# Two transformer blocks on one core: head sums of four tiles side by side, their roots spread and their halves exchanged by GpSimd's DMAs, and the last tiles' norm placed among the scores

## The chip, the cores and the metric

The kernel runs on one NeuronCore of a Trainium2 chip. TensorE (PE) multiplies matrices into PSUM, VectorE (DVE) and ScalarE (ACT) work element by element, GpSimd (POOL) and SyncE (SP) mostly issue DMAs; each has its own instruction queue and works through it in order. The metric is the device time of one execution in microseconds (us), smaller is better. All data are 32-bit floats. A program matmul of this type shows as two records in the trace, so counts in the trace are twice those of the code.

## The reference

Two blocks follow each other on 512 tokens of width 1024. The first has two layers and carries 256 context tokens along in its first layer (768 columns then, 512 later). What the change touches is the norm and the rotation of queries and keys, the same in all three layers:

```python
def q_heads(p_q, qg, n_heads, n_kv, rope):
    B, n, _ = p_q.shape
    q = rmsnorm(p_q.reshape(B, n, n_heads, HEAD_DIM), qg)
    if rope is not None:
        q = apply_rope(q, *rope)
...
def rmsnorm(x, g):
    y = x32 * lax.rsqrt(jnp.mean(x32 * x32, axis=-1, keepdims=True) + EPS)
...
    x1, x2 = x[..., :half], x[..., half:]
    return jnp.concatenate([x1 * c - x2 * s, x2 * c + x1 * s], axis=-1)
...
x = x + gt1 * latent_mixer(...)          # global attention, window attention, convolution, gated
x = x + gt2 * expert_choice_ffn(...)     # 16 experts, each takes its best tokens
...
# second block: banded attention and dilated attention, gates, output product
```

A head has 64 features, so each token needs one mean of squares per head, and in the rotation each half of 32 features meets the other.

## The kernel before

Activations are kept with features on partitions and tokens along the free axis. A tile is 128 features, that is two heads, by 768 or 512 tokens. `PLAN` holds one list of jobs for each layer (0 and 1 are the first block's, 2 is the second block). Every engine walks the same list and does its own part of each job, so this list sets the order on all of them; semaphores order them against each other.

A layer begins with the projections. `qk` makes one tile of queries or keys on TensorE (`product`, L1076), 10 tiles in layers 0 and 1 and 13 in layer 2. ScalarE squares it out of PSUM (`squares`), VectorE copies it out of PSUM to its place (L2396) and so frees one of three PSUM slots that the projections take in turn. Then comes `hs`, the head sum: TensorE multiplies the squares by a 128 x 128 matrix with a block of ones for each head (L1341). So the sum of a head stands in all 64 rows of that head, ready for use. ScalarE takes the square root (`root`), VectorE inverts it (L2404) and scales the tile with it and a gain (L2406). `swap` is four DMAs on ScalarE's queue (L1983), which bring each half of 32 features to where the other half is; `rot` is three VectorE operations with sine and cosine (L2416 to L2418). `pipelined` writes these jobs one or two tiles behind the projection that they belong to. `v` makes the values (L1204).

Then the scores. A unit is one block of 128 queries for two heads. `S` is the score product (L1355); VectorE takes it out of PSUM with mask and row maximum (L2582), ScalarE does the exponential, TensorE turns the result in steps `T` (L1367) of up to two key tiles into two PSUM banks used alternately, and the banks are copied out by ScalarE (even steps, L2079) and VectorE (odd steps, L2606). `V` is the product with the values (L1401), `side` are pieces of the convolution's projection between them (L1141). `attention_order` writes this order. Score 0 needs the rotated tile `qa3` and all before it; only the rotation of the last tile `qb3` stands behind score 1.

After the attention come gates, branches, output product, the router and the experts, whose weights stream from HBM.

GpSimd loads parameters, clears the rows in which the experts' outputs are added (L1810), and later gathers and adds rows by index.

Of the kernel before, what the change touches and what calls it, by code (L numbers as in the profile page):

```python
# [14 lines left out]
ALU = mybir.AluOpType  # L15
# [3 lines left out]
P = 128  # L19
D = 1024  # L20
KD = D // P
# [79 lines left out]
def program(nc, x, c, ctx_in, c_ctx, w_ada, b_ada, g_mix, g_ffn, w_in, qg_a, kg_a, qg_b, kg_b, sink_b, conv_w,  # L101
            w_branch, w_out, w_router, w_e_gate, w_e_up, w_e_down, norm_gain_2, w_in_2, q_norm_a_2, k_norm_a_2,
            sinks_a_2, q_norm_b_2, k_norm_b_2, w_out_2, consts, out):
    with ExitStack() as stack:
# [58 lines left out]
        roots = [rs, pr[:, 1, :]]  # L163
        squares = [sq, pr[:, 2, :]]
        turn_terms = [[b.rearrange("p (c f) -> p c f", c=2) for b in (pr[:, 0, 0:NX], merged[:, 4 * NT:4 * NT + NX])]] * 2
        turn_terms.append([pr[:, 0, 0:NX].rearrange("p (c f) -> p c f", c=2), pr[:, 0:2, NX:NT]])
# [198 lines left out]
        def pipelined(l, jobs):  # L365

            order, sums, rots, swaps = [], [], [], []
            for j in jobs:
                order.append(j)
                if swaps:  # L370
                    order.append(("swap",) + swaps.pop(0))
                while len(rots) > 1:
                    order.append(rots.pop(0))
                if sums:
                    t = sums.pop(0)
                    order.append(("hs",) + t)
                    rots.append(("rot",) + t)
                    swaps.append(t)
                if j[0] == "qk":
                    sums.append(j[1:])  # L380
            order += [("swap",) + t for t in swaps] + rots
            for t in sums:
                order += [("hs",) + t, ("swap",) + t, ("rot",) + t]
            return order
# [63 lines left out]
        def plan_layer(l):  # L448
# [14 lines left out]
            first = pipelined(l, first)  # L463
            if l == 1:
                first.insert(1, ("nc", l))
            attention, last = attention_order(l), first.pop()
            assert last == last_rot(l, 1)
            attention.insert(attention.index(("S", l, 1)) + 1, last)
# [4 lines left out]
        def plan_second():  # L473
# [3 lines left out]
            return pipelined(2, first) + attention_order(2) + [("wt", 2, m, t) for m in range(4) for t in range(NX // P)]  # L477
# [37 lines left out]
        qn_ready = event("head_normed", of("hs"))  # L515
        q_ready = event("head_rotated", of("rot"))
        s_swapped = [sem(f"head_halves_swapped{n}") for n in range(2)]
        rots = of("rot")
        rot_number = {j[1:]: n for n, j in enumerate(rots)}
# [418 lines left out]

        def halves(w):
            return [(0, 512)] + ([(512, w)] if w > 512 else [])  # L940

        def qk_dest(l, name):
# [3 lines left out]
            return {"ka": k2a, "qa": q2a, "kb": k2b, "qb": q2b}[name[:2]][:, int(name[2:] or 0), :]  # L946

# [48 lines left out]
        def _(pe):  # L996
# [131 lines left out]
            def run(j):  # L1128
# [67 lines left out]
                elif kind == "v":  # L1196
# [3 lines left out]
                    n, nt = (P, 6) if l < 2 else (P, 4) if j[2] == 0 else (CH, 4)  # L1200
                    b = begin(j)
# [132 lines left out]
                elif kind == "hs":  # L1334
# [3 lines left out]
                    need(qsq_ready, ("qk",) + j[1:])  # L1338
# [5 lines left out]
                elif kind in ("swap", "rot"):  # L1344
# [421 lines left out]
        def _(pool):  # L1766
# [35 lines left out]

            load_params(pool, 1)
            pool.memset(clear, 0.0).then_inc(s_clear, 1)
            pool.dma_start(wr[:, :, :], w_router[0].rearrange("(k p) e -> p k e", p=P)).then_inc(s_router, 16)
            pool.wait_ge(s_clear, 1)
            pool.wait_ge(q_ready.sem, q_ready.at["rot", 0, "ka"])
            for t in range(NT // P):
                st, r = ("x", t * P) if t < NX // P else ("c", t * P - NX)
                pool.dma_start(sums[st][r:r + P, :], clear).then_inc(s_zeroed, 16)  # L1810
            for l in range(DEPTH):
                if l == 1:
                    pool.wait_ge(oT_ready.sem, oT_ready.at["O", 1, 2 * TILES[1] - 1])
# [27 lines left out]
                else:  # L1841
                    for i in range(1, ROUNDS):
                        pool.wait_ge(piece_full.sem, piece_full.at["in", i - 1, KD - 1])
                        fetch_rows(1, i, (0, 1))

# [1018 lines left out]
```

## Time and profile before

| | us |
|---|---|
| median of 3 runs | 3043.05 |
| lowest and highest | 3042.87, 3044.59 |
| the profiled execution | 3041.93 |
| its span, first to last instruction | 3039.8 |
| TensorE busy | 2926.5 |
| VectorE busy | 1115.6 |
| ScalarE busy | 622.8 |
| GpSimd busy | 78.3 |

Spans of the trace count from the first instruction; the 2.1 us between the profiled execution's time and its span lie outside the trace. The chain of waits follows the last instruction back to what released it, step by step; 87% of it is TensorE. An idle engine costs nothing unless this chain runs through what it waits for.

### The profile page before, as it was taken

Reading aid. Unit: us, or ns where it says so; the run is one execution under the profiler, and the core shown is the slowest. Engines: PE = TensorE matmul, PEld = TensorE weight load, DVE = VectorE, ACT = ScalarE, POOL = GpSimd, SP = SyncE. Lnnn points to the kernel's source line nnn. Section 1 sums busy time; section 2 is a strip of 40 time slices with the busy share of each in tenths; the row PEclk is TensorE's granted clock in tenths of the full one; section 3 lists DMA queues with packets and bytes.
Section 4 is the critical chain, followed back from the end, with each engine's and each line's share of the span. In section 5 each row is a group of like instructions: output and inputs, shape, how many; then the busy total and the mean of one; then the engine's idle time right before and its main releaser. Section 6 shows DMA issues by size and latency. Waiting matters only on the chain.

```text
span 3039.8 us, 33448 instructions
## 1 busy us (share of the span) xinstructions
PE 2926.5 (96%) x13265; PEld 1464.3 (48%) x13265; DVE 1115.6 (37%) x1678; ACT 622.8 (20%) x1157; POOL 78.3 (3%) x92
## 2 busy tenths in 40 slices
PE   7999999999999999999999999999979998999999
PEld 4565655555555222222234655677433333334547
DVE  4764546566614000000147554334121110138352
ACT  3145530000002110101022453111011101021161
POOL 1000000000000001102000000000000000000000
PEclk9999999999999999999999999999989999999999
DMA  8230013443523899999971201223489999974300
GB/s 256 66 94 15 15 38 129 174 165 125 165 78 111 355 374 396 368 401 349 364 208 38 80 28 30 74 83 90 180 337 417 418 418 418 418 227 114 83 1 28
DMA packets 252321, 587.50 MB, mean 193 GB/s; under 512 B 64280, under 2 KB 143912, under 8 KB 231048
## 3 DMA queue, kind: packets, MB, share of 16 engines
q1 hardware_dynamic: 237072, 554.02, 49.4%
q0 software_dynamic: 7680, 22.62, 2.5%
q10 hardware_dynamic: 7416, 8.71, 1.2%
q8 instruction: 108, 1.77, 0.2%
q14 instruction: 45, 0.37, 0.0%
HBM read 561.44 MB, written 15.21 MB: 190 GB/s over the span
## 4 chain that ended last, share of the span: by engine, by line
PE 87%; DMA 7%; DVE 3%; issue 1%; ACT 1%; SPq 1%; ACTq 0%; DVEq 0%; POOL 0%; POOLq 0%
PE ps L1076 26%; PE ps L1527 10%; PE ps L1651 7%; PE ps L1539 5%; PE ps L1141 5%; PE ps L1096 5%; PE ps L1191 5%; PE ps L1367 3%; PE ps L1355 3%; PE ps L1401 3%; PE ps L1204 2%; PE ps L1588 2%; PE ps L1165 2%; DMA ring<-in_w_e_up 1%; DMA ring<-in_w_e_down 1%; PE ps L1341 1%
## 5 line engine op out<-in xcount | busy, mean ns | idle before, releaser
L1076 PE MATMUL ps<-hT,ring 128*128 128x512 f32 (+1 forms) x1696 | 604.5, 514 | 3.5 <-ACT hT L1889 3.4
L1076 PEld LDWEIGHTS ps<-hT,ring 128*128 128x128 f32 x1696 | 321.9, 191 | 276.0 <-issue 251.9
L1527 PE MATMUL ps<-ring,hT 128*64 128x512 f32 x992 | 235.9, 605 | 3.0 <-DMA ring<-in_w_e_up 3.0
L1141 PE MATMUL ps<-hT,ring 128*128 128x512 f32 (+1 forms) x448 | 181.5, 533 | 0.7 <-DVEq L1874 0.7
L1651 PE MATMUL ps<-ring,hT 128*64 128x512 f32 x640 | 157.6, 602 | 17.4 <-DMA ring<-in_w_e_down 10.0
L1889 ACT ACTIVATE prob<-prob,nms 128x768 f32<-128x768 f32 (+5 forms) x224 | 159.2, 711 | 14.9 <-DVE nms L2582 4.5
L1191 PE MATMUL ps<-merged,ring 128*128 128x512 f32 (+1 forms) x384 | 142.7, 526 | 3.1 <-issue 3.1
L1367 PE MATMUL ps<-con,prob 128*128 128x128 f32 x872 | 140.1, 283 | 3.5 <-DVE merged L2606 1.6
L1076 PE MATMUL ps<-obuf,ring 128*128 128x512 f32 (+1 forms) x384 | 142.1, 523 | 0.0
L1367 PEld LDWEIGHTS ps<-con,prob 128*128 128x128 f32 x872 | 96.4, 140 | 91.8 <-issue 78.8
L1889 ACT ACTIVATE prob<-ps 128x768 f32<-128x768 f32 (+2 forms) x55 | 36.7, 667 | 490.7 <-PE ps L1076 418.9
L2732 DVE TENSOR_TENSOR qbuf<-qbuf,ps 128x1536 f32<-128x1536 f32 x8 | 14.0, 1754 | 335.1 <-ACT qbuf L1889 335.1
L1527 PEld LDWEIGHTS ps<-ring,hT 128*64 128x64 f32 x992 | 63.4, 137 | 145.3 <-issue 144.5
L1539 PE MATMUL ps<-ring,hT 128*32 128x512 f32 x992 | 121.1, 598 | 0.5 <-ACT hT L1889 0.5
L2794 DVE SCALAR_TENSOR_TENSOR xT<-ps,mod,xT 128x512 f32<-128x512 f32 x40 | 30.0, 751 | 245.2 <-PE ps L1588 244.6
L2079 ACT COPY merged<-ps 128x512 f32<-128x512 f32 (+1 forms) x128 | 71.5, 559 | 169.7 <-PE ps L1367 129.8
L1191 PEld LDWEIGHTS ps<-merged,ring 128*128 128x128 f32 x384 | 71.2, 190 | 70.5 <-issue 67.4
L1651 PE MATMUL ps<-obuf,hT 128*64 128x512 f32 x232 | 99.2, 603 | 5.1 <-DMA vbuf<-in_w_e_down 3.5
L1355 PE MATMUL ps<-kbuf,obuf 64*128 64x256 f32 (+2 forms) x576 | 100.9, 464 | 3.0 <-DVEq L1874 1.0
L1076 PEld LDWEIGHTS ps<-obuf,ring 128*128 128x128 f32 x384 | 72.4, 190 | 62.8 <-issue 59.5
L2582 DVE CUSTOM_DVE_ANT_0 prob<-ps,zero 128x768 f32<-128x768 f32 (+1 forms) x80 | 68.1, 851 | 88.6 <-PE ps L1355 81.0
L1651 PEld LDWEIGHTS ps<-ring,hT 128*64 128x64 f32 x640 | 49.6, 138 | 105.1 <-issue 104.4
(368 smaller groups left out, 3675.1 us busy)
## 6 DMA issues: line engine op xcount, KB each, us to landing
ring<-in_w_e_gate SPq DMA_DIRECT2D x79, 1024.0 KB, 15.4
ring<-in_w_e_up SPq DMA_DIRECT2D x65, 1024.0 KB, 14.4
ring<-in_w_e_down SPq DMA_DIRECT2D x60, 1024.0 KB, 13.5
ring<-in_w_in SPq DMA_DIRECT2D x49, 1024.0 KB, 6.1
ring<-in_w_ada SPq DMA_DIRECT2D x48, 1024.0 KB, 6.7
merged<-in_w_e_up SPq DMA_DIRECT2D x25, 1024.0 KB, 14.8
merged<-in_w_e_down SPq DMA_DIRECT2D x19, 1024.0 KB, 12.6
merged<-in_w_e_gate SPq DMA_DIRECT2D x18, 1024.0 KB, 16.0
```

Of the source, the lines that this page charges most:

```text
L1076: mm = pe.matmul(ps[:, b + a:b + e], lhs[:, k, :], rhs[:, k, a:e], start=k == 0, stop=k == nk - 1)
L1096: mm = pe.matmul(ps[:, bank:bank + HALF], lhs[:, k, :], rhs[:, k, :], start=first and k == 0, stop=k == 3, skip_group_check=not first)
L1141: mm = pe.matmul(ps[:, BANK[SIDE]:BANK[SIDE] + hi - lo], ring3(slot)[:, k, m % 2 * P:(m % 2 + 1) * P], h3[:, k, lo:hi], start=k == 0, stop ...
L1191: mm = pe.matmul(ps[:, b:b + e - a], w[:, k, :], m3[:, k, a:e], start=k == 0, stop=k == KD - 1)
L1355: mm = pe.matmul(ps[:, b[a] + c0:b[a] + c0 + w], q[r, u["g"], u["q0"]:u["q0"] + P], k[r, u["kj"], k0:k0 + w], start=True, stop=True)
L1367: mm = pe.transpose(ps[:, o:o + P], scored(j[1], j[2], a, u)[:, m * P:(m + 1) * P], ident)
L1401: mm = pe.matmul(out_, v(tiles[m], col), exp_, start=m == 0, stop=m == len(tiles) - 1, tile_position=(0, a * HD))
L1527: mm = pe.matmul(ps[e * CX:(e + 1) * CX, b + h * 512:b + (h + 1) * 512], lhs, second_weights(slot_of[sub], e, h), start=k == 0, stop=k == ...
L1539: mm = pe.matmul(ps[q:q + CC, b + 1024:b + 1536], lhs, second_weights(slot_of[k % 2], e, h), start=k == 0, stop=k == KD - 1, tile_position ...
L1651: mm = pe.matmul(to, lhs[:, k - 1 + j, s0:s0 + CX], second_weights(own[e], j, h), start=k + j == 1, stop=k + j == KD, tile_position=(0, e ...
L1889: return sc.activation(o, i, f, **kw)
L2079: A.do(sc.copy(*turned_to(j)), tb_done[r], j)
```

## The change

The narrow matrix has 32 columns, 16 of each head, and `tile_position=(0, 32 * r)` puts the product of tile r of a quad in PSUM rows 32r to 32r+31. So four tiles of squares (`squares` has four places now) give one PSUM tile, of which ScalarE takes one root and VectorE one inverse (`inv`). `spread` brings the inverse roots back from 32 rows to 128, one DMA for each tile of the quad, in which each row is read four times; they go to `merged` (to `qbuf` for the last quad of layers 0 and 1, to `obuf` in layer 2). `nrm` scales each tile. `swap` exchanges halves for the whole quad: four DMAs for each run of tiles that lie side by side. Both kinds of DMA are issued from GpSimd's queue, in `spread_and_swap`. `rot` is as before, in full width.

`pipelined` now collects four tiles, and does one stage behind each later projection: sum and inverse, then the four scales, then the four rotations. Quads in layer 0: ka, kb, qa0, qa1; qa2, qa3, qb0, qb1; qb2, qb3. In layer 1 the first is qa0, qa1, ka, kb. In layer 2 there are three of four tiles and one of one. In layers 0 and 1 the jobs of the last quad go among the scores, together with the rotations of qb0 and qb1: behind score 1 these two rotations and the last quad's inverse and spread, behind score 3 its scales and its swap, behind score 5 its rotations.

```diff
+            for a, e in halves(NT):
+                for r, t in enumerate(quads[j]):
+                    if width(*t) >= e:
+                        mm = pe.matmul(ps[32 * r:32 * (r + 1), b + a:b + e], con[:, C_HEAD + HD - 16:C_HEAD + HD + 16],
+                                       squares[r][:, a:e], start=True, stop=True, tile_position=(0, 32 * r))
-            for a, e in halves(width(*j[1:])):
-                mm = pe.matmul(ps[:, b + a:b + e], con[:, C_HEAD:C_HEAD + P], squares[hs_number[j] % 2][:, a:e],
-                               start=True, stop=True)
...
+                made += 1
+                if made % 4 == 0 or made == len(tiles):
+                    n = (made - 1) // 4
+                    quad = tiles[4 * n:made]
+                    sums = [("hs", l, n), ("inv", l, n), ("spread", l, n)]
+                    normed = [("nrm",) + t for t in quad] + [("swap", l, n)]
+                    rots = [("rot",) + t for t in quad]
+                    if made == len(tiles) and l < 2:
+                        (rots_before,), = waiting
+                        waiting = [[rots_before[:2] + sums[:1]]]
+                        late = [rots_before[2:] + sums[1:], normed, rots]
...
+            for n, jobs in enumerate(late):
+                at = attention.index(("S", l, 2 * n + 1)) + 1
+                attention[at:at] = jobs
...
+            def spread_and_swap(quad):
+                pool.wait_ge(inverted.sem, inverted.at[quad])
...
+                for r, t in enumerate(quads[quad]):
+                    w = width(*t)
+                    root_rows = bass.AP(sqrs, 32 * r * 2 * NT + col, [[2 * NT, 32], [0, P // 32], [1, w]])
+                    pool.dma_start(inverse_of(quad)[:, r, 0:w], root_rows).then_inc(s_spread, 16)
+                pool.wait_ge(qn_ready.sem, qn_ready.at[("nrm",) + quads[quad][-1]])
...
+                for a, e in kinds(quad):
+                    tiles = tiles_from(*quads[quad][a], e - a)
+                    for r in range(0, P, HD // 2):
+                        to, at = slice(r, r + HD // 2), r + HD // 2 if r % HD == 0 else r - HD // 2
+                        pool.dma_start(exchange_of(quad)[to, a:e, :], tiles[at:at + HD // 2]).then_inc(s_swapped, 16)
...
             pool.wait_ge(s_clear, 1)
+            spread_and_swap(hs_of[0][0])
             pool.wait_ge(q_ready.sem, q_ready.at["rot", 0, "ka"])
...
+            for quad in hs_of[0][1:]:
+                spread_and_swap(quad)
```

VectorE's queue in layer 0 from the second half of score 1 to the copy of the turned scores. Line 2582 is the score's mask and maximum, 2416 to 2418 a rotation, 2606 the copy. Before:

```order
L2582 ISA prob,nms<-ps,zero 128x768
L2582 ISA nms 128x1
L2416 TENSOR_TENSOR merged<-merged,con 128x512
L2417 TENSOR_TENSOR obuf<-obuf,con 128x512
L2418 TENSOR_TENSOR obuf<-obuf,merged 128x512
L2606 COPY merged<-ps 128x4x128
```

And now, with 2671 for the score, 2505 to 2507 for a rotation, 2489 for the inverse and 2695 for the copy:

```order
L2671 ISA prob,nms<-ps,zero 128x768
L2671 ISA nms 128x1
L2505 TENSOR_TENSOR merged<-merged,con 128x512
L2506 TENSOR_TENSOR obuf<-obuf,con 128x512
L2507 TENSOR_TENSOR obuf<-obuf,merged 128x512
L2505 TENSOR_TENSOR merged<-merged,con 128x512
L2506 TENSOR_TENSOR obuf<-obuf,con 128x512
L2507 TENSOR_TENSOR obuf<-obuf,merged 128x512
L2489 RECIPROCAL sq_rs<-sq_rs 64x512
L2489 RECIPROCAL sq_rs<-sq_rs 64x256
L2695 COPY merged<-ps 128x4x128
```

One rotation has become two, and the inverse of the last quad stands between them and the copy.

TensorE's queue in layer 0 from tile qb2 to the first values. Line 1076 is a projection, 1341 a head sum, 1204 the values. Before:

```order
L1076 MATMUL ps<-hT,ring 128x512 x8
L1076 MATMUL ps<-hT,ring 128x256 x8
L1341 MATMUL ps<-prob,con 128x512
L1341 MATMUL ps<-prob,con 128x256
L1076 MATMUL ps<-hT,ring 128x512 x8
L1076 MATMUL ps<-hT,ring 128x256 x8
L1341 MATMUL ps<-sq_rs,con 128x512
L1341 MATMUL ps<-sq_rs,con 128x256
L1204 MATMUL ps<-ring,hT 128x128 x48
```

And now, with 1131, 1400 and 1261 for the same:

```order
L1131 MATMUL ps<-hT,ring 128x512 x8
L1131 MATMUL ps<-hT,ring 128x256 x8
L1400 MATMUL ps<-prob,con 32x512 x4
L1400 MATMUL ps<-prob,con 32x256 x4
L1131 MATMUL ps<-hT,ring 128x512 x8
L1131 MATMUL ps<-hT,ring 128x256 x8
L1261 MATMUL ps<-ring,hT 128x128 x48
```

The sums of qa2, qa3, qb0 and qb1 stand together behind qb2, and none stands behind qb3.

## Rows read from the trace of the kernel before

**Rows 1.** The page: the span and TensorE's busy time, share and instructions.
```profile
span 3039.8 us, 33448 instructions
...
PE 2926.5 (96%) x13265; PEld 1464.3 (48%) x13265; DVE 1115.6 (37%) x1678; ACT 622.8 (20%) x1157; POOL 78.3 (3%) x92
```

**Rows 2.** Chain of waits, layer 0: start, length in us, what (records).
```profile
170.01 1.29 PE ps L1341 x4
...
207.72 0.44 PE ps L1367 x4
...
209.60 0.58 PE ps L1367 x4
```

**Rows 3.** Chain of waits, layer 1: a sum, a projection tile, a value tile.
```profile
1646.38 0.86 PE ps L1341 x2
1647.23 6.87 PE ps L1076 x16
...
1670.41 10.72 PE ps L1204 x96
```

**Rows 4.** TensorE's timeline, layer 0: start, length, instructions, [idle before, releaser].
```profile
192.18 1.56 PE L1355 MATMUL ps<-kbuf,obuf 64*128 64x512 f32 x8
194.42 0.63 PE L1367 MATMUL ps<-con,prob 128*128 128x128 f32 x4 [0.68 <-DVE merged L2606]
...
214.79 1.51 PE L1401 MATMUL ps<-merged,vbuf 128*64 128x256 f32 x12
216.24 0.66 PE L1367 MATMUL ps<-con,prob 128*128 128x128 f32 x4
```

**Rows 5.** VectorE's timeline, layer 0, behind score 1 and behind score 5.
```profile
190.65 0.08 DVE L2582 DVE_READ_ACCUMULATOR2_ANT nms<- 128x1 f32 x1
191.40 0.69 DVE L2416 TENSOR_TENSOR merged<-merged,con 128x512 f32<-128x512 f32 x1 [0.67 <-DMA merged<-obuf]
...
193.58 0.69 DVE L2606 COPY merged<-ps 128x512 f32<-128x512 f32 x1
...
213.89 0.08 DVE L2582 DVE_READ_ACCUMULATOR2_ANT nms<- 128x1 f32 x1
214.47 0.69 DVE L2606 COPY merged<-ps 128x512 f32<-128x512 f32 x1 [0.50 <-PE ps L1367]
```

**Rows 6.** TensorE's timeline: the modulation product in four column groups.
```profile
24.30 3.66 PE L1217 MATMUL ps<-ring,silc 128*32 128x256 f32 x64
```

**Rows 7.** TensorE's timeline, second block: score 1.
```profile
2879.42 0.49 PE L1355 MATMUL ps<-kbuf,qbuf 64*128 64x128 f32 x4 [0.82 <-DVEq L1874]
```

**Rows 8.** VectorE's timeline, layer 1: inverses of 256 and 512 columns, a scale.
```profile
1594.33 1.75 DVE L2369 RECIPROCAL sq_rs<-sq_rs 128x256 f32<-128x256 f32 x1
...
1631.75 1.02 DVE L2406 SCALAR_TENSOR_TENSOR kbuf<-kbuf,pv,sq_rs 128x768 f32<-128x768 f32 x1
...
1645.80 3.35 DVE L2404 RECIPROCAL sq_rs<-sq_rs 128x512 f32<-128x512 f32 x1 [0.39 <-ACT sq_rs L1889]
```

**Rows 9.** GpSimd's issues at L1810, their landings, and those of ScalarE's swaps (L1983).
```profile
93.22 2.13 POOL L1810 DMA_DIRECT2D expert_sums_x<-qbuf  x4 [78.60 <-DVE kbuf L2418]
...
DMA to landing us min/median/max: 3.0/5.2/7.3
...
DMA to landing us min/median/max: 1.9/2.0/6.6
```

**Rows 10.** Windows: us, busy us (records) of each engine, granted clock, DMA share, GB/s.
```profile
28.00:30.00 2.00, 0.00 (x0) 1.00 1.04 406
30.00:32.00 2.00, 1.86 (x3) 0.55 1.01 401
32.00:34.00 2.00, 2.00 (x15) 0.60 1.04 414
...
180.00:190.00 10.00, 8.03 (x45) 4.83 (x44) 5.79 (x11) 4.39 (x7) 0.00 (x0) 1.00 0.69 210
...
1640.00:1680.00 40.00, 40.00 (x159) 23.05 (x158) 36.58 (x32) 5.82 (x9) 0.00 (x0) 1.00 0.14 34
```

More of the change, by code:

```diff
@@ L162, in program @@
         cond = pr[0:2 * KD, 2, 0:P]
[L163 to L166, printed above, removed]
+        roots = [rs, sq]
+        squares = [pr[:, r, :] for r in range(4)]
+        by_tile = merged[:].rearrange("p (r t) -> p r t", t=NT)
+        inverse_roots = [by_tile[:, 0:4, :]] * 2 + [obuf[:, 0:4 * NX].rearrange("p (r t) -> p r t", t=NX)]
+        turn_terms = [by_tile[:, 4:8, 0:NX]] * 2 + [obuf[:, 4 * NX:8 * NX].rearrange("p (r t) -> p r t", t=NX)]
         rsn = pr[:, 3, 0:NX]
@@ L365, in pipelined @@
         def pipelined(l, jobs):
-            order, sums, rots, swaps = [], [], [], []
+            tiles = [j[1:] for j in jobs if j[0] == "qk"]
+            order, waiting, made = [], [], 0
             for j in jobs:
                 order.append(j)
[L370 to L384, printed above, removed]
+                for stages in waiting:
+                    order += stages.pop(0)
+                waiting = [stages for stages in waiting if stages]
+                if j[0] != "qk":
+                    continue
+                made += 1
[9 more added lines that the diff above has]
+                        late = [rots_before[2:] + sums[1:], normed, rots]
+                    else:
+                        waiting.append([sums, normed, rots])
+            assert not waiting
+            return order, late if l < 2 else []
         SHORT = ("rb", "rr", "lg")
@@ L476, in plan_second @@
             first += [("v", 2, 1), ("v", 2, 2)] + [("silg", 2, d) for d in range(4)]
-            return pipelined(2, first) + attention_order(2) + [("wt", 2, m, t) for m in range(4) for t in range(NX // P)]
+            return pipelined(2, first)[0] + attention_order(2) + [("wt", 2, m, t) for m in range(4) for t in range(NX // P)]
         SEVEN = ("p1", "p6", "p5", "p7", "p2", "p4", "p3")
@@ L937, in width, with summed @@
             return NT if l == 0 or (l == 1 and name in ("ka", "kb")) else NX
+        def summed(quad):
+            wide = [r for r, t in enumerate(quads[quad]) if width(*t) == NT]
+            return [(slice(0, 32 * len(quads[quad])), 0, NX)] + ([(slice(32 * wide[0], 32 * (wide[-1] + 1)), NX, NT)] if wide else [])
         def halves(w):
@@ L1844, in _ @@
                         fetch_rows(1, i, (0, 1))
+            for quad in hs_of[2]:
+                spread_and_swap(quad)
         class Engine:
@@ L2362, in run @@
                 kind, l = j[0], j[1]
-                w = width(l, j[2] if kind in ("qk", "hs") else "")
+                w = width(l, j[2] if kind in ("qk", "nrm") else "")
                 if kind == "ns":
@@ L2400, in run @@
                             V.do(v.tensor_tensor(h3[:, d, 0:NX], m3[:, d, 0:NX], rsn, ALU.mult), h_ready, (2, "mix", d, 0))
-                elif kind == "hs":
-                    V.need(rms_ready, j)
-                    root = roots[hs_number[j] % 2]
-                    V.do(v.reciprocal(root[:, 0:w], root[:, 0:w]))
+                elif kind == "inv":
+                    quad = ("hs",) + j[1:]
+                    V.need(rms_ready, quad)
+                    root, parts = roots[hs_number[quad] % 2], summed(quad)
+                    for r, a, e in parts:
+                        ins = v.reciprocal(root[r, a:e], root[r, a:e])
+                        if a == parts[-1][1]:
+                            V.do(ins, inverted, quad)
+                        else:
+                            V.do(ins)
+                elif kind == "nrm":
+                    dve.wait_ge(s_spread, spread_at[quad_of[j[1:]]])
```

109 lines of the change are left out of this document (74 added, 35 removed).

## The prediction

> **What bounds the kernel now.** I read the page first: TensorE is busy 2926.5 of 3039.8 us [rows 1], so only what shortens TensorE's queue, or opens a gap in it, changes the time. Then the chain of waits in order of time over the three stretches where query and key tiles are made (about 41 to 183, 1585 to 1693 and 2701 to 2850 us). There it runs through TensorE alone: a projection tile, a head sum, the next tile. So each head sum costs its full length: 1.29 us for a tile of 768 tokens [rows 2], 0.86 us for one of 512 [rows 3]. Last I read the timelines of TensorE and VectorE behind the first scores, where the change puts work. There TensorE already waits for VectorE's copy of turned scores: 0.68 us at 194.42 [rows 4, 5]. VectorE has time to spare among the projections, little among the scores.
>
> **The head sums (gain).** Before there are 10 sums of 1.29 us in the first layer, 8 of 0.86 and 2 of 1.29 in the second, 13 of 0.86 in the second block: 12.90 + 9.46 + 11.18 us. Now each group of up to four tiles is one quad of narrow products in four column groups. The trace has this form once, in the modulation product: 32 program matmuls (two records each) of 256 columns take 3.66 us [rows 6], or 0.46 us for each four, and one alone of this width takes 0.43 (1.29 less 0.86). So four cost what one costs. I count 1.29 for each of the three quads of layer 0 and the first of layer 1, 0.86 for the other six: 3.87 + 3.01 + 3.44. The gains are 9.03, 6.45 and 7.74, together 23.2 us. A single or double tile in a quad costs as much as four.
>
> Entering and leaving a split array costs something: a turn of four 128-column transposes takes 0.44 us behind a full-array product but 0.58 behind the split value product [rows 2]. That is 0.15 us a change. Ten quads have 20 changes: +3.0 us (bounds 0 and 3.0). The Trainium skill, TensorEngine Tiling (Array Packing), Key Properties, says that changing the tiling mode drains TensorE; by that rule, the trace agrees. Left out, the sum would be 3.0 us lower.
>
> **Swaps off ScalarE, the last rotation off the start of the second block's scores.** ScalarE's queue was not what TensorE waited for among the projections: nothing there. In block 2 the last rotation now runs before the scores, so VectorE takes the first scores at once and the 0.82 us wait at 2879.42 [rows 7] goes: -0.8 us.
>
> **Work put behind score 1 of layers 0 and 1 (loss).** Before, VectorE does three operations of 0.69 us there, from 191.40, and its copy of the turned scores starts at 193.58 [rows 5]. Now it does two rotations (six operations at a pace of 0.73: 4.4 us) and inverts the last quad: 3.35 + 1.75 us for 512 and 256 columns [rows 8]. Half the partitions are used; I take the full price, since each instruction walks the same columns. Its queue was free of scores at 190.73. So 190.9 + 4.4 + 5.2 = 200.4, and the copy ends at 201.1. TensorE's next turn, at 194.42 before, waits for this copy because it uses its bank: it now starts at 201.25, 6.8 us later. In layer 1 the quad is 512 wide, 1.75 us less: 5.1 us. ScalarE, free of the swap DMAs, is ready earlier there, which gains nothing, as VectorE ends last. Sum +11.9 us. Behind the stall TensorE is full again [rows 4], so none of it is caught up.
>
> **Behind score 3**: two scale steps, 2 x 1.05 us at 768 columns [rows 8], less at 512. The copy behind them is used by a turn 2.6 us later, so they are covered, if the spread roots have landed: inverted at 200.4, needed at 208 or so. The last two DMAs have 7.6 us; GpSimd's landed in 3.0 to 7.3 us [rows 9]. Nothing counted, and up to 2 us a layer if not.
>
> **Behind score 5**: two rotations, 4.4 us, between 213.97 and the copy at 214.47, whose bank TensorE turns into at 216.24 [rows 4, 5]. 214.1 + 4.4 + 0.7 + 0.15 = 219.35: +3.1 us, in both layers: +6.2.
>
> **The clock.** After 2.2 us without a product, at 30.1 us, the granted clock of the next 4 us was 0.55 and 0.60 [rows 10]: most of it at the lower of the two levels, 1.2 instead of 2.4 GHz. 4 us at 0.575 lose 1.7 us. The stalls behind score 1 leave TensorE idle 8 and 6 us. I take one fall each: +3.4 us (bounds 0, and 6.8 if the 3.1 us gaps bring a fall too).
>
> **The front of layer 1.** A quad now goes root, inversion, four spread DMAs, four scale steps, exchange DMAs, rotations, all in VectorE's order, ahead of copies that free the projections' three PSUM slots. The worst is layer 1, whose tiles take 6.87 us [rows 3]. From the present times less the removed sums: the first quad's sum ends at 1628.6, its root and inversion (1.9 and 5.2) at 1635.8. Then 4 issues of 0.53 [rows 9] and a landing x behind the last; 3.7 for the scale steps; 12 issues (5.9 from first to last) and x; 8.7 for four rotations; 0.8 for the next copy: 1656.6 + 2x. TensorE wants this slot at 1663.8: slack for x up to 3.6 us. The second quad follows the same way (inversion 3.4, 4 and 4 issues, two rotations): its key rotation ends at 1671.6 + 4x, wanted at 1687.1: x up to 3.9. The last issue of a swap on ScalarE's queue landed in 2.0 us in the median, 6.6 at most; GpSimd's six cleared rows of 512 KB in 3.0, 5.2, 7.3 [rows 9]. Here DMAs move 64 to 393 KB, between the two: x = 3 to 4, +0.5 us (bounds 0 and 13.7, at 7.3). Layer 0 has 10.32 us a tile and block 2 has more tiles behind its quads; by the same walk both keep over 4 us at x = 3, and I count nothing. The Trainium skill, DMA: Bandwidth & Descriptors, Anatomy of one DMA, gives about 2.0 us plus the bytes over 436 GB/s for a GpSimd DMA, an estimate of 2.9 us for 393 KB; no run here shows it yet, and with it the half microsecond would be nothing. GpSimd's other work waits behind these groups: clearing the expert sums, issued at 93.22 before [rows 9], comes some 30 us later; who waits for it is VectorE at the first convolution step, deep in the scores of layer 0. Its gathers come after the attention. So neither is on the path.
>
> **Sum.** -23.2 + 3.0 - 0.8 + 11.9 + 6.2 + 3.4 + 0.5 = +1.0 us on the profiled execution's 3041.93 us: 3042.9. The median of the runs is 1.1 us above that one, so 3044.0.
>
> **Rivals.**
> *The stalls are cheaper* (faster). If the clock does not fall and changes of the array's split cost nothing, 6.4 us go: 3037.6; if the inversion on 64 partitions takes half, another 4.3 us: 3033. For it: the gaps of up to 1 us at the scores' start leave the granted clock at 1.00 from 180 to 190 [rows 10]. Against it: the two new gaps are six to eight microseconds long, and rows 2 show the 0.15 us.
> *GpSimd's transfers land late* (slower). The mechanism is in the front of layer 1: VectorE stands in its queue before a rotation, behind it the copy that frees a slot. It decides from x = 3.6 us. At 5.2 us, the median of GpSimd's rows, the second quad's rotation ends at 1692.4, 5.3 us late: 3048.8 with the same sum; at 7.3 us 13.7 us late: 3057. For it: the only GpSimd transfers of this kind in the trace. Against it: they are larger and write to HBM, and the DMA engines' busy share is 0.14 in this stretch [rows 10]. The Trainium skill, DMA: Bandwidth & Descriptors, Issuing engine by pattern, calls the sync and scalar path generally faster; that speaks for this rival.
> *The narrow products don't run side by side.* Then the quads cost 33.5 us and the time is 3067. Against it: rows 6, the same form with four different moving operands.
>
> **Chances.** The forecast's case 0.58, cheaper stalls 0.16, late transfers 0.23, no concurrency 0.03. About 0.2% (6.1 us) is what a measurement of this kernel tells from no change, so faster is below 3037 and slower above 3049. From the cases: faster 0.15 (the cheaper stalls, nearly all), slower 0.27 (late transfers for the larger part, no concurrency, and the forecast's case with a fall of the clock at all four gaps and late scale steps), same 0.58. The range for 8 in 10 goes from 3035 to 3054.
>
> **What would show it.** Head sums: ten places of 0.9 to 1.3 us, 10 to 13 us in all. TensorE's waits: a gap of 7.5 to 8 us behind score 2 of layer 0 and 6 in layer 1, both on VectorE's copy of turned scores; 3 us two turns behind score 5; granted clock near 0.5 behind the first two. Wrong would be: VectorE waiting for DMAs ahead of a scale step or rotation at the front of layer 1, a value tile that starts late, or gaps in block 2. If the gaps behind score 1 are much shorter, the inversion was cheaper than I took it.

## The result, and the profile after the change

| | before | after |
|---|---|---|
| median of the runs, us | 3043.45 (7 runs) | 3057.02 (7 runs) |
| lowest and highest | 3042.87, 3044.59 | 3051.62, 3061.28 |
| the profiled execution | 3041.93 | 3060.48 |

The ratio is 1.0046, 95% interval 1.0036 to 1.0056: 0.46% slower, 13.6 us. The forecast was 3044.0, the range ended at 3054. The profiled execution is 18.5 us longer than that of before, and 3.5 us above the changed kernel's own median; the account below is made from it.

The page of the changed kernel, which answers to [rows 1], with its waits of the turns (L1426) and scores (L1414):

```profile
span 3058.3 us, 33312 instructions
...
PE 2920.7 (96%) x13265; PEld 1454.8 (48%) x13265; DVE 1026.2 (34%) x1659; ACT 606.4 (20%) x1138; POOL 131.3 (4%) x193
...
PE 80%; DMA 10%; DVE 6%; issue 1%; POOL 1%; ACT 1%; SPq 1%; DVEq 0%; ACTq 0%; POOLq 0%
...
L1426 PE MATMUL ps<-con,prob 128*128 128x128 f32 x872 | 142.1, 286 | 21.3 <-DVE merged L2695 20.5
...
L1414 PE MATMUL ps<-kbuf,obuf 64*128 64x256 f32 (+2 forms) x576 | 104.8, 479 | 6.8 <-DVE obuf L2507 6.7
```

The same three lines of the page of before:

```profile
PE 87%; DMA 7%; DVE 3%; issue 1%; ACT 1%; SPq 1%; ACTq 0%; DVEq 0%; POOL 0%; POOLq 0%
...
L1367 PE MATMUL ps<-con,prob 128*128 128x128 f32 x872 | 140.1, 283 | 3.5 <-DVE merged L2606 1.6
...
L1355 PE MATMUL ps<-kbuf,obuf 64*128 64x256 f32 (+2 forms) x576 | 100.9, 464 | 3.0 <-DVEq L1874 1.0
```

TensorE is busy only 5.8 us less, though the head sums lost far more: other products have become slower. The chain now runs for 6% through VectorE and 10% through DMAs, where it was 3% and 7%. TensorE waits 20.5 us for VectorE's copy of turned scores, 1.6 before, and 6.7 us for a rotation.

The head sums. TensorE's timeline from one quad to the next, in layer 0 (768 columns) and in the second block (512):

```profile
94.82 1.50 PE L1400 MATMUL ps<-prob,con 128*32 128x512 f32 x16
96.25 41.55 PE L1131 MATMUL ps<-hT,ring 128*128 128x512 f32 x128
137.73 1.50 PE L1400 MATMUL ps<-prob,con 128*32 128x512 f32 x16
...
2775.05 1.06 PE L1400 MATMUL ps<-prob,con 128*32 128x512 f32 x8
2776.05 27.73 PE L1131 MATMUL ps<-hT,ring 128*128 128x512 f32 x64
2803.71 1.06 PE L1400 MATMUL ps<-prob,con 128*32 128x512 f32 x8
```

From its start to the start of the next product a quad takes 1.43 us (768) or 1.00 (512), where one full sum took 1.29 or 0.86 [rows 2, 3]. That is not its whole price, because the products next to it take longer too. From one quad of 512 to the next it is 28.66 us, and four projection tiles of 6.87 us [rows 3] lie between them: 1.2 us are left for the quad. For 768 columns the last experiment below gives 1.63. So four sums cost what one costs and about 0.3 us more for entering and leaving the split array, as predicted. By these prices the ten quads (four of 768, six of 512) take 13.7 us in place of 33.5.

The scores of layer 0, which answer to [rows 4]. S is the score product L1414, T the turns L1426, L1196 a side product:

```profile
175.28 2.82 PE L1414 MATMUL ps<-kbuf,obuf 64*128 64x512 f32 x8 [2.49 <-DVE obuf L2507]
...
185.23 1.56 PE L1414 MATMUL ps<-kbuf,obuf 64*128 64x512 f32 x8
194.74 1.09 PE L1426 MATMUL ps<-con,prob 128*128 128x128 f32 x4 [7.95 <-DVE merged L2695]
195.62 3.62 PE L1196 MATMUL ps<-hT,ring 128*128 128x512 f32 x4
...
202.13 1.88 PE L1196 MATMUL ps<-hT,ring 128*128 128x512 f32 x4
...
221.80 0.66 PE L1426 MATMUL ps<-con,prob 128*128 128x128 f32 x4 [2.91 <-DVE merged L2695]
```

VectorE's queue ahead of that 7.95 us wait, which answers to [rows 5]:

```profile
188.02 0.69 DVE L2507 TENSOR_TENSOR obuf<-obuf,merged 128x512 f32<-128x512 f32 x1
188.75 5.12 DVE L2489 RECIPROCAL sq_rs<-sq_rs 64x512 f32<-64x512 f32 x2
193.90 0.69 DVE L2695 COPY merged<-ps 128x512 f32<-128x512 f32 x1
```

Two rotations, then the inversion at full price on 64 partitions, then the copy, as the prediction had it: a gap of 7.5 to 8 us, read 7.95. In layer 1 it is 6.20 (predicted 6), behind score 5 it is 2.91 and 2.92. But the first score itself waits 2.49 us for a rotation, and the same eight records take 2.82 us there and 1.56 at 185.23, the side product 3.62 and 1.88. Windows show why: us, busy us of TensorE (records), granted clock, DMA share, GB/s:

```profile
175.00:183.00 8.00, 7.57 (x26) 0.79 1.10 357
183.00:205.00 22.00, 14.05 (x62) 0.77 0.48 135
215.00:225.00 10.00, 7.09 (x43) 0.91 0.00 0
225.00:240.00 15.00, 15.00 (x79) 0.95 0.01 2
1693.00:1710.00 17.00, 12.83 (x65) 0.80 0.87 269
```

Behind each idle stretch some products ran at the lower of the two levels, 1.2 in place of 2.4 GHz. That happens three times in each of layers 0 and 1: at the first score, behind score 1 and behind score 5. What it costs shows from the first to the thirteenth score of layer 0, in the changed kernel, in the experiment that halves the bytes of the spreads, and in the one that takes the front apart:

```profile
175.28:262.16 86.88, 75.85 (x409) 44.35 (x409) 52.31 (x87) 39.09 (x73) 3.25 (x6) 0.90 0.24 73
...
174.05:259.42 85.37, 73.96 (x409) 43.59 (x409) 52.31 (x87) 40.29 (x74) 3.25 (x6) 0.94 0.26 78
...
173.66:244.68 71.02, 70.27 (x409) 41.94 (x409) 49.29 (x88) 40.29 (x74) 2.15 (x4) 1.00 0.26 84
```

The second and third numbers are the length of the stretch and TensorE's busy time in it, for the same 409 records.

The fronts. VectorE's timeline in layer 0 and layer 1; L2497 is the first scale step of a quad, L2505 its first rotation:

```profile
157.48 4.18 DVE L2497 SCALAR_TENSOR_TENSOR obuf<-obuf,pv,merged 128x768 f32<-128x768 f32 x4 [5.81 <-DMA merged<-sq_rs]
170.90 0.69 DVE L2505 TENSOR_TENSOR merged<-merged,con 128x512 f32<-128x512 f32 x1 [9.24 <-DMA merged<-obuf]
...
1653.92 1.54 DVE L2497 SCALAR_TENSOR_TENSOR obuf<-obuf,pv,merged 128x512 f32<-128x512 f32 x2 [8.30 <-DMA merged<-sq_rs]
1665.28 0.69 DVE L2505 TENSOR_TENSOR merged<-merged,con 128x512 f32<-128x512 f32 x1 [6.98 <-DMA merged<-kbuf]
...
1687.27 3.12 DVE L2497 SCALAR_TENSOR_TENSOR obuf<-obuf,pv,merged 128x512 f32<-128x512 f32 x4 [7.45 <-DMA merged<-sq_rs]
1697.55 0.69 DVE L2505 TENSOR_TENSOR merged<-merged,con 128x512 f32<-128x512 f32 x1 [7.17 <-DMA merged<-obuf]
```

These are the waits that the prediction named as the sign of late transfers. The spread DMAs of GpSimd by size, with us to landing, and what TensorE has of it: the first values of layer 1, its first score, and a gate tile of the second block:

```profile
merged<-sq_rs POOLq DMA_DIRECT2D x10, 384.0 KB, 7.0
obuf<-sq_rs POOLq DMA_DIRECT2D x13, 256.0 KB, 5.2
```

```profile
1674.89 5.37 PE L1261 MATMUL ps<-ring,hT 128*128 128x128 f32 x46 [2.07 <-DVEq L1958]
...
1701.92 2.93 PE L1414 MATMUL ps<-kbuf,obuf 64*128 64x512 f32 x8 [4.17 <-DVE obuf L2507]
...
2885.24 8.80 PE L1131 MATMUL ps<-hT,ring 128*128 128x512 f32 x16 [2.21 <-DVEq L1958]
```

A projection of 16 records takes 7.03 us at full clock, here 8.80.

### The profile page after: what moved, and what is told of

Read it like the earlier page. It is cut to its first block, busy times and chain, and to the rows that moved or that the text cites. A ratio compares the mean times of both kernels' runs of the same rounds, so it can differ in the third digit from the quotient of the medians.

```text
span 3058.3 us, 33312 instructions
## 1 busy us (share of the span) xinstructions
PE 2920.7 (96%) x13265; PEld 1454.8 (48%) x13265; DVE 1026.2 (34%) x1659; ACT 606.4 (20%) x1138; POOL 131.3 (4%) x193
## 4 chain that ended last, share of the span: by engine, by line
PE 80%; DMA 10%; DVE 6%; issue 1%; POOL 1%; ACT 1%; SPq 1%; DVEq 0%; ACTq 0%; POOLq 0%
PE ps L1131 23%; PE ps L1586 10%; PE ps L1710 7%; PE ps L1196 5%; PE ps L1598 5%; PE ps L1151 5%; PE ps L1246 5%; PE ps L1414 4%; PE ps L1426 3%; PE ps L1460 3%; PE ps L1220 2%; PE ps L1647 2%; DMA ring<-in_w_e_up 1%; DMA ring<-in_w_e_down 1%; DVE sq_rs L2489 1%
## 5 line engine op out<-in xcount | busy, mean ns | idle before, releaser
L1131 PEld LDWEIGHTS ps<-hT,ring 128*128 128x128 f32 x1696 | 321.7, 191 | 279.6 <-issue 254.3
L1196 PE MATMUL ps<-hT,ring 128*128 128x512 f32 (+1 forms) x448 | 188.1, 549 | 0.7 <-DVEq L1958 0.7
L1973 ACT ACTIVATE prob<-ps 128x768 f32<-128x768 f32 (+2 forms) x70 | 46.9, 670 | 639.7 <-PE ps L1131 501.1
L1973 ACT ACTIVATE prob<-prob,nms 128x768 f32<-128x768 f32 (+5 forms) x224 | 159.2, 711 | 23.9 <-DVE nms L2671 14.1
L1426 PE MATMUL ps<-con,prob 128*128 128x128 f32 x872 | 142.1, 286 | 21.3 <-DVE merged L2695 20.5
L1426 PEld LDWEIGHTS ps<-con,prob 128*128 128x128 f32 x872 | 97.9, 142 | 111.5 <-issue 93.6
L1414 PE MATMUL ps<-kbuf,obuf 64*128 64x256 f32 (+2 forms) x576 | 104.8, 479 | 6.8 <-DVE obuf L2507 6.7
L1196 PEld LDWEIGHTS ps<-hT,ring 128*128 128x128 f32 x448 | 80.1, 197 | 45.8 <-issue 42.9
```

The costliest lines, as they stand in the source:

```text
L1131: mm = pe.matmul(ps[:, b + a:b + e], lhs[:, k, :], rhs[:, k, a:e], start=k == 0, stop=k == nk - 1)
L1196: mm = pe.matmul(ps[:, BANK[SIDE]:BANK[SIDE] + hi - lo], ring3(slot)[:, k, m % 2 * P:(m % 2 + 1) * P], h3[:, k, lo:hi], start=k == 0, stop ...
L1414: mm = pe.matmul(ps[:, b[a] + c0:b[a] + c0 + w], q[r, u["g"], u["q0"]:u["q0"] + P], k[r, u["kj"], k0:k0 + w], start=True, stop=True)
L1426: mm = pe.transpose(ps[:, o:o + P], scored(j[1], j[2], a, u)[:, m * P:(m + 1) * P], ident)
L1973: return sc.activation(o, i, f, **kw)
```

## The experiments

Medians are of the runs named; the kernel before ran beside each at 3042.9 to 3043.3. Edits are to the changed kernel unless said otherwise.

**The inverse of the last quad early.** It now fills a wait of VectorE for swap DMAs ahead of the scores.

```diff
-                        waiting = [[rots_before[:2] + sums[:1]]]
-                        late = [rots_before[2:] + sums[1:], normed, rots]
+                        waiting = [[sums + rots_before[:2]]]
+                        late = [rots_before[2:], normed, rots]
```

> Only the inverse and spread of the last quad of layers 0 and 1 move: from behind score 1 to ahead of the rotations of qa2 and qa3, where VectorE stood idle for 9.2 us (layer 0) and 7 us (layer 1) waiting for swap DMAs. Theory VectorE's queue (the wait behind score 1 is the length of what stands ahead of the copy of turned scores): the gap of 7.95 us in layer 0 shrinks by 5.1 to about 2.8, that of 6.20 us in layer 1 by 3.4 to about 2.8; the gaps behind score 5 (2.91, 2.92) stay. 8.6 us less, 3057 -> 3048, a little less still if a shorter gap lets the clock stay up (to 3045). Theory late transfers (what costs the time is that GpSimd's DMAs land late): the gaps behind score 1 stay, 3057. Theory clock only (the falls come from the start of the scores, not from the gap behind score 1): 3048, and the clock behind the gap as low as before.

3046.48 us (3042.24 to 3049.98, 11 runs). TensorE's timeline in layers 0 and 1:

```profile
189.19 0.63 PE L1426 MATMUL ps<-con,prob 128*128 128x128 f32 x4 [2.80 <-DVE merged L2695]
213.99 0.66 PE L1426 MATMUL ps<-con,prob 128*128 128x128 f32 x4 [2.91 <-DVE merged L2695]
...
1707.88 0.63 PE L1426 MATMUL ps<-con,prob 128*128 128x128 f32 x4 [2.79 <-DVE merged L2695]
```

The gaps are 2.80 and 2.79, as the theory of VectorE's queue had them, and 10.5 us went by the medians, 8.6 of them gap. The rest fits the clock: the granted clock from 183 to 205 us is 1.00, where it was 0.77. This is against both rivals: late transfers would have left the gaps and 3057, and the third theory, whose 3048 the time alone does not exclude, would have left the clock low.

**All late work taken apart.** One rotation or scale step ahead of a score, behind the copy of the step before.

```diff
-            for n, jobs in enumerate(late):
-                at = attention.index(("S", l, 2 * n + 1)) + 1
-                attention[at:at] = jobs
+            before_qb, normed, rots = late
+            placed = {2: before_qb[:1], 3: before_qb[1:2], 4: before_qb[2:] + normed[:1], 5: normed[1:], 7: rots[:1], 8: rots[1:]}
+            for s, jobs in placed.items():
+                at = attention.index(("S", l, s))
+                attention[at:at] = jobs
```

> The inverse early as in e1, and the rest of the late work of layers 0 and 1 taken apart: one rotation or scale step just ahead of each of scores 2, 3, 4, 5, 7 and 8, behind the copy of turned scores of the step before, where VectorE idles 3 us per score. Theory VectorE's queue: all four gaps go back to those of the kernel before (0.7 and 0.4 us): 7.3 + 2.9 + 5.8 + 2.9 = 18.9 us less, and 3 to 4 us of slow clock behind them: 3057 -> 3035 (3033 to 3038), below the kernel before by some 8 us. Theory late transfers: VectorE waits for a DMA ahead of scale steps wherever they stand, and at most half of it is won: 3047. What stays in both: the late first score in both layers and the 2.2 us gap ahead of the second block's scores.

3032.82 us (6 runs), 0.9964 of before (0.9952 to 0.9976). No wait of 0.6 us or more is left in layers 0 and 1 behind the first score. So the places of the late work cost the changed kernel 24.2 us, gaps and clock together, which is more than the 13.6 us that it lost.

**The same, with the inverse left behind score 1.** As the second, but the first edit is not made and the inverse stays alone behind score 1.

> As e2, but the inverse stays behind score 1, alone: the rotations are taken apart, the inverse is not. Theory VectorE's queue: the gap behind score 1 is 7.95 - 4.4 = 3.6 us in layer 0 and 6.20 - 4.4 = 1.8 in layer 1, the gaps behind score 5 are gone: 8.8 + 5.8 = 14.6 us less, 3057 -> 3042 (a little lower if the clock falls less). With e2 it gives the price of an inversion on 64 partitions in TensorE's time: 3.6 + 1.8 less the 1.1 of before = 4.3 us if it costs as much as one on 128, about 0 if half. Theory late transfers: as e2, no difference between the two.

3038.11 us (3033.84 to 3044.64, 11 runs).

```profile
191.10 1.09 PE L1430 MATMUL ps<-con,prob 128*128 128x128 f32 x4 [3.62 <-DVE merged L2699]
...
1707.93 0.63 PE L1430 MATMUL ps<-con,prob 128*128 128x128 f32 x4 [1.85 <-DVE merged L2699]
```

Gaps of 3.62 and 1.85 us, expected 3.6 and 1.8. The inversion on 64 partitions costs what one on 128 does. By the medians it is 5.3 us of TensorE's time, where 4.3 were expected; the runs of this version lie 10.8 us apart.

**The swaps issued by ScalarE.** The same DMAs, at the same jobs, on ScalarE's queue.

```diff
+                elif kind == "swap":
+                    quad = ("hs",) + j[1:]
+                    A.need(qn_ready, ("nrm",) + quads[quad][-1])
...
-                        pool.dma_start(exchange_of(quad)[to, a:e, :], tiles[at:at + HD // 2]).then_inc(s_swapped, 16)
+                            act.dma_start(exchange_of(quad)[to, a:e, :], tiles[at:at + HD // 2]).then_inc(s_swapped, 16)
```

> Only the queue changes that issues the swap DMAs of all quads: ScalarE's as in the kernel before, in place of GpSimd's; the spread DMAs stay with GpSimd. Theory GpSimd's queue (its DMAs land late because of who issues them): the swaps land 1 to 2 us behind their last issue as before; first scores of layers 0 and 1 and the value tile on time, block 2's gap gone: 1.5 + 2.1 + 3.2 + 2.2 us and some slow clock, 3057 -> 3046 to 3048. Theory transfer (the DMAs take long because 0.5 to 1.6 MB go from SBUF to SBUF at once at some 200 GB/s, whoever issues): landings and gaps as they are, 3055 to 3058, and slower if ScalarE, waiting in its queue for the scale steps, is late with squares and value copies.

3077.53 us (4 runs). Landings of the swaps, first in the changed kernel, then here, and a new wait here:

```profile
DMA to landing us min/median/max: 1.8/2.7/9.2
```

```profile
DMA to landing us min/median/max: 1.9/2.3/8.3
...
210.03 0.84 PE L1426 MATMUL ps<-con,prob 128*128 128x128 f32 x4 [3.61 <-ACT merged L2164]
```

From the last scale step of layer 1's second quad to its first rotation VectorE waits 7.11 us here, 7.17 in the changed kernel. So the queue is not what makes them late, and my second theory stands. The time was outside its 3055 to 3058, on the side that it had named: 20 us slower, because ScalarE stands ahead of its swaps waiting for scale steps, with other work behind. The trace shows 13 us of new waits: for its copies of turned scores 3.61 us in layer 0 and 3.10 in layer 1, for its squares 1.85 and 0.95 ahead of two quads, and 5.72 in place of 2.21 ahead of a gate tile. The other 7 us I did not trace. With this order of jobs, the swaps of whole quads don't fit into ScalarE's queue.

**Half the bytes in the spreads.** Each spread DMA brings only half of the columns.

```diff
-                    w = width(*t)
+                    w = width(*t) if quad[1] < 2 and quad[2] == 2 else width(*t) // 2
```

> Leaves work out: each spread DMA brings only the first half of the columns, except those of the last quad of layers 0 and 1, so the scale steps use old numbers in the other half. Same count of DMAs, same queue, half the bytes. Theory transfer (time by bytes): in the changed kernel the first issue of a spread to the first scale step takes 7.5 us for 1.0 MB, 9.4 for 1.3 and 10.6 for 1.6, that is 1.3 us and 5.9 us per MB; halved it is 4.4, 5.2 and 5.9 us. Scale steps, swaps and rotations come 3 to 5 us sooner, so the late values and first score of layer 1, the 1.5 us of layer 0 and the gap of block 2 shrink or go: 3057 -> 3046 to 3050. Theory fixed latency (GpSimd's queue and the number of DMAs): the times stay, 3057.

3045.91 us (10 runs), 11.1 less. VectorE's first scale steps in layer 0 come at 110.26 and 152.95 us in place of 114.87 and 157.48; the landing's median is 2.9 us and was 5.7:

```profile
110.26 2.07 DVE L2497 SCALAR_TENSOR_TENSOR kbuf<-kbuf,pv,merged 128x768 f32<-128x768 f32 x2 [1.25 <-DMA merged<-sq_rs]
...
DMA to landing us min/median/max: 2.5/2.9/6.1
```

The first group takes 5.8 us from the first issue (104.5), 10.6 in the changed kernel (104.30 to 114.87); the fit gave 5.9. The first score of layer 0 is on time (1.02 us of wait, as before), that of layer 1 waits 2.71 in place of 4.17, and no gate tile waits. So the time to landing goes with the bytes of the group; the count of DMAs and their queue were the same. The gaps behind scores 1 and 5 are as they were (7.96, 2.91, 6.17, 2.92).

**The front taken apart too.** On top of the second experiment:

```diff
-                        waiting = [[sums + rots_before[:2]]]
+                        waiting = [[sums + rots_before[:1]]]
...
-                        waiting.append([sums, normed, rots])
+                        waiting.append([sums, normed, rots] if l != 1 or n else [sums, normed, [], rots])
...
-                    if first_of_branch(l, j[2]):
-                        need(q_ready, last_rot(l, u["br"]))
+                    if l < 2 and j[2] < 4:
+                        need(q_ready, ("rot", l, ("ka" if l == 0 else "kb", "qa1", "qa2", "qa3")[j[2]]))
```

> On top of e2: in layers 0 and 1 the rotation of qa3 also stands among the scores, ahead of score 1, with qb0 and qb1 ahead of scores 2 and 3, and the first scores wait only for their own query tile; in layer 1 the rotations of the first quad stand one projection tile later, so that the copy which frees a PSUM slot is ahead of them. Theory (the landing of spread and swap is waited for twice ahead of the first score, and VectorE's order turns it into TensorE's wait): e2's wait of 2.83 us ahead of layer 0's first score goes to 0.6 to 1.0, the 2.10 us ahead of layer 1's values to 0, the 4.43 us ahead of its first score to about 2, with the slow products behind them (2.93 in place of 1.56 us and 3.21 in place of 1.98): 3033 -> 3024 (3022 to 3027). If the landing itself were what TensorE waits for, wherever the rotations stand, nothing: 3033.

3020.74 us (5 runs), 0.9929 of before (0.9915 to 0.9942). TensorE's first scores:

```profile
173.66 1.56 PE L1419 MATMUL ps<-kbuf,obuf 64*128 64x512 f32 x8 [1.02 <-ACTq L1963]
...
1680.53 1.56 PE L1419 MATMUL ps<-kbuf,obuf 64*128 64x512 f32 x8 [0.98 <-issue]
```

12.1 us less than in the second experiment, expected 9 (the range ended at 3022). Both waits are those of the kernel before, and the products run at 1.56 us. The DMAs are the same; moved is what stands behind them in VectorE's queue, and the first scores wait only for the tiles that they use.

**The second block taken apart, alone.** Rotations ahead of scores 4, 6, 8, 10 and 13.

> The changed kernel with one edit, in the second block alone: the four rotations of its third quad and the rotation of qb3 move from ahead of the scores to single places ahead of scores 4, 6, 8, 10 and 13 (the first 16 scores use none of these tiles); the scale step of qb3 stands ahead of score 5. Theory VectorE's queue behind late swaps: the gap of 2.21 us at 2885.24, where TensorE waits for a PSUM slot of the gate tiles, and the slow clock behind it (8.80 in place of 7.03 us for the same 16 records) go, 4.0 us: 3057 -> 3053. Against it: VectorE idles only 1.4 to 2.1 us per score in this block, a rotation takes 2.2; if the mask and maximum of a score come late, up to 0.8 us for each of five come back: no change, 3057.

3056.57 us (5 runs), no gain.

```profile
2906.37 0.70 PE L1424 MATMUL ps<-kbuf,qbuf 64*128 64x256 f32 x4 [0.96 <-DVEq L1968]
2922.51 0.70 PE L1424 MATMUL ps<-kbuf,qbuf 64*128 64x256 f32 x4 [1.68 <-DVEq L1968]
```

The wait for the gate tile is gone, and 2.6 us came back as waits among these shorter scores. The rival that I had named "against" took most of it, and a value tile waited 1.59 us besides.

**Both together.**

> e6 and the second block's edit of e5 together: the sum of the two gains, 3020 (3017 to 3024), if VectorE's queue is the cause in all places. Then it is about 37 us below the changed kernel and 23 us, the worth of the narrow head sums, below the kernel before.

3022.0 us (5 runs): no gain over 3020.74, by the same two waits (0.97 and 1.68 us).

**The second block between its gate tiles.** On top of the front taken apart:

```diff
+                    if made == len(tiles) and l == 2:
+                        (normed_before, rots_before), = waiting
+                        waiting = [[normed_before, [], rots_before[:2], rots_before[2:]], [sums, [], [], normed, rots]]
```

> On top of e6, in the second block: the rotations of the third quad come two behind gate tile silg0 and two behind silg1, the scale step of qb3 behind silg1 and its rotation behind silg2, so that VectorE takes each gate tile out of PSUM before it stands before swap DMAs, and nothing is put among the scores. Theory VectorE's queue: the wait ahead of the gate tiles (1.23 us in e6's trace, 2.21 in the changed kernel's, and slow products behind it) goes and nothing comes back: 3020.7 -> 3017 to 3020. If e7's lack of a gain came from something else than its rotations ahead of scores 6 and 10 (waits of 0.97 and 1.68 us), no gain here either: 3021.

3019.92 us (3018.29 to 3020.99, 5 runs), 0.9925 of before. The wait ahead of the gate tiles is gone from the trace and nothing comes back, but 0.8 us is within what the runs of both kernels differ. It is the fastest version measured.

**Full sums in the same places.**

```diff
-                                mm = pe.matmul(ps[32 * r:32 * (r + 1), b + a:b + e], con[:, C_HEAD + HD - 16:C_HEAD + HD + 16],
-                                               squares[r][:, a:e], start=True, stop=True, tile_position=(0, 32 * r))
+                                mm = pe.matmul(ps[:, b + a:b + e], con[:, C_HEAD:C_HEAD + P],
+                                               squares[r][:, a:e], start=True, stop=True)
```

> e6 with full head sums in place of the narrow ones: the same places, but each of a quad's tiles is a product with all 128 columns into all 128 rows, one after the other (each overwrites the one before, so the output is not the reference's: it leaves the sums of three of four tiles out). It measures the worth of the narrow sums alone. By the sum of the prediction: 33.5 us of full sums in place of 10.3 us and 3.0 us of changes of the array's split: 3020.7 + 20.2 = 3041 (3041 to 3044, with no price for the changes 3044). If narrow products did not run side by side, 3018 to 3021.

3038.33 us (11 runs), 17.6 more than with narrow sums, where 20.2 was expected.

```profile
95.88 5.32 PE L1401 MATMUL ps<-prob,con 128*128 128x512 f32 x16
101.04 41.44 PE L1132 MATMUL ps<-hT,ring 128*128 128x512 f32 x128
142.32 5.32 PE L1401 MATMUL ps<-prob,con 128*128 128x512 f32 x16
```

A quad takes 5.16 us. From it to the next, with the same 128 records between, it is 46.44 us here and 42.91 in the changed kernel (94.82 to 137.73), so the narrow quad costs 3.53 less, 1.63 us. Over ten quads the rows give 19.8 us, close to the 20.2 expected. That the time shows 2.2 less has two parts in the traces. The wait of 1.23 us ahead of the second block's gate tiles is not there with full sums. And TensorE's waits for expert weights leave the two kernels 3 us closer at the start of layer 1 than at the first score of layer 0. The second is one trace of each, so whether the weight stream takes back part of any gain ahead of it stays open.

## Why the prediction was wrong

The account, in us, against the profiled execution of before. For the read values, starts of TensorE's same work are compared in the two traces, and its waits are taken from the rows:

| term | predicted | read |
|---|---|---|
| head sums, with the changes of the split | -20.2 | -19.8 |
| last rotation of block 2 ahead of the scores | -0.8 | -0.8 |
| gaps behind score 1 | +11.9 | +13.1 (7.95 - 0.68, 6.20 - 0.41) |
| gaps behind score 5 | +6.2 | +5.8 (2.91, 2.92) |
| slow products behind a fall of the clock | +3.4 | +14.1 |
| small waits at the first scores that are gone | 0 | -2.0 |
| late transfers | +0.5 | +8.4 |
| sum | +1.0 | +18.8 |

The traces are 18.5 us apart. The changed kernel's was 1.2 us ahead before the first head sum, which the change does not touch, and lost about 1 us in the experts' stages between layers 0 and 1.

**What held.** Where VectorE's work would stand, whom it would hold, and for how long: four gaps, each within 0.5 us. The two experiments on the inverse hit their gaps to 0.1 us. The narrow sums cost one for four and 0.3 us, so this term is right within 0.4 us.

**First miss: the clock, 10.7 us.** The price of a fall was about right and their number was not. From the first to the thirteenth score of layer 0 TensorE is busy 70.27 us in the version with the front apart. In the changed kernel it is busy 75.85 us with the same records: 5.6 more, for three falls. With half the bytes in the spreads, where the first score is on time, it is 73.96, or 3.7 for two falls; with only the first score late (the second experiment) it is 71.92, or 1.7 for one. In layer 1 it is 76.88 in the changed kernel and 70.17 before, 6.7 for three. So a fall is 1.7 to 2.2 us, and I took 1.7. I counted one a layer. There were three in each, and one in the second block (8.80 in place of 7.03 us). Small waits of the kernel before, at its first scores, give back 2.0 us: 0.53 and 0.42 us in layer 0, 0.52 and 0.64 in layer 1, of which 0.16 is left. The upper bound in the prediction, four falls, left out those at late first scores, because it took these to be on time.

**Second miss: the landing time x, 7.9 us.** The walk through layer 1's front was right in form. Put the measured values in: from the last issue to the first use 7.2 us (spread) and 1.3 (swap) for the first quad, 5.7 and 4.7 for the second. The sum for the first is 8.5 where 7.2 were free: 1.3 late, read 2.07. For both quads it is 18.9 where 15.6 were free: 3.3 late, read 4.17 - 0.98 = 3.2. What failed was x = 3 to 4. I chose it between the rows of ScalarE's swaps and of GpSimd's clears [rows 9] by the size of each DMA alone. But four of these are in flight together, 1.0 to 1.6 MB. The window from 104 to 115 us of the changed kernel, where the four spreads of a group fly, moves 143 GB/s, which is just their 1.6 MB. With half the bytes a group takes 5.8 in place of 10.6 us. The trace of the changed kernel shows the four of this group land 5.0, 6.3, 7.5 and 9.0 us behind their own issues, so one lands about every 1.8 us, at some 200 GB/s, and the walk needs the last one. With half the bytes they take 2.9, 3.7, 3.8 and 4.1 us. By the Trainium skill, DMA: Bandwidth & Descriptors, Anatomy of one DMA, the estimate was 2.9 us for one of 393 KB; these took 7.0 in the median, and the measurement decides. The bound of 7.3 us for x came from rows; it covers the average, but not the 8.4 us of layer 0 below.

**Third: "layer 0 and block 2 keep over 4 us" failed for the same reason.** Layer 0's quad of four tiles of 768 columns needed 8.4 us for the spread and 6.7 for the swap behind the last issue, and the first score waited 1.5 us longer than before. In block 2 VectorE stood before four rotations until 2874.86, with the copy that frees a gate tile's slot behind them: a wait of 2.21 us, and 1.6 us more in all, since two waits of 0.2 and 0.37 us ahead of head sums are gone.

**The rival of late transfers** had the right mechanism and the right side, but a price of its own of 5 to 14 us on a sum that held two falls of the clock. Its 3057 at x = 7.3 is the measured time; it gets there by another sum, since x was smaller on average (4.7) and the clock made up the difference, so that this number agrees by luck. I gave it 0.23 and ended the range at 3054. The two terms are tied: what lands late makes TensorE idle at the first score, and idling there slows the products behind it. I took them as independent.

**What the change is worth** without its side effects: the narrow sums bring 20 us by rows and 18 by the last experiment, and the fastest version is 23 us faster than the kernel before. The changed kernel lost 24 us by where it put the late work and 12 by where it waits for DMAs.

## What to carry to other kernels

When work moves into another engine's queue, cost the instruction that stands behind it, and place it behind the copies that others wait for, one piece for each pause that the timeline shows. Price the case of a fall of the clock behind every new idle stretch of TensorE, also behind those that a late transfer makes. For DMAs issued in a group, add the bytes of the group and take the rate from a window in which such transfers run; neither the landing of a single one nor the queue that issues them tells it.

## What the runs showed that I had not expected

- Less than half of the price of the split array stands in the quad's own rows: 0.14 us of it. The rest, about 0.2 us, is in the full-array products behind it (27.66 us for 64 records in place of 4 x 6.87). It has to be read from one quad to the next. The Trainium skill, TensorEngine Tiling (Array Packing), Key Properties, says that a change of mode drains TensorE; the rows agree, at about 0.3 us for both changes.
- A wait of 2.80 us behind score 1 left the products behind it at full speed (granted clock 1.00 from 183 to 205 us), one of 2.91 us behind score 5 in the same trace was followed by slow ones (0.83 from 215 to 225 us), and so was one of 2.21 us in the changed kernel's second block. What decides it, no run here was made to tell.
- An inversion on 32 or 64 partitions takes what it takes on 128: 3.34 and 3.35 us for 512 columns.
- The changed kernel's seven runs lie 9.7 us apart. Those of the kernel before lie 1.7 us apart beside it, and 6.5 beside other experiments; the five with the front apart lie within 4.4 us. No run tells what makes the difference.
